# Layer 0 of a two-layer diffusion block: output gates, norms, decay sums and turning in one stage, modulation thirds inside the q,k,v projection, gate spreads inside other stages

## The diff under test

Work is moved between phases and phases are merged; the results are the same.

1. `mla_latents`: the matmuls for the lower and the upper half of the rotary rows alternate, in 2 jobs instead of 4.
2. The three modulation thirds of `mla_norm`, `gdn_norm` and `gdn_cumsum` (24 chunks) are now in `gdn_qkv`: two chunks behind each of the 12 blocks, in banks that this phase did not use.
3. `keep_mla` and `fetch_mla` are no phases any more: the DMAs are issued at the start of `gdn_qkv` and of `gated_norm`, and waited for at the end of these.
4. `gdn_gate_inputs`, `gdn_norm`, `gdn_cumsum` and `gdn_tokens` become one phase, `gdn_prepare`. PE's 12 gate jobs stand between the steps of the norms and the decay sums. The values a,b are computed with their 32 columns as the weights and the tokens moving, and turned by 6 small matmuls. Silu of the gates comes last.
5. The `spread_gate` phases are gone. Their matmuls and copies stand in `gated_norm` (layer 0: both gates, 8 units of 4 matmuls; layer 1: only the latent half of m[2], 2 units) and, for m[5] of layer 1, in `out_norm` (2 units). The layer norm rows are loaded at the start of `gated_norm`.

```diff
-            for rows in (slice(0, ROPE), slice(ROPE, P)):
-                for a, b_ in ALL:
-                    def products(bk, rows=rows, a=a, b_=b_):
-                        for k in range(KB):
+            for a, b_ in ALL:
+                def products(bk, a=a, b_=b_):
+                    for k in range(KB):
+                        for rows in (slice(0, ROPE), slice(ROPE, P)):
                             mm = nc.tensor.matmul(bk[rows, 0:b_ - a], slot(idx, KB, ROPE)[:, k, :], UT[:, k, a:b_],
...
         def mla_norm():
...
-                    if g:
-                        mod.pe_rows(range(KB))
...
         def gdn_qkv():
...
+            mods = [Modulation(l, third, ((4, 5), (6, 7))[i % 2], 18456 + 512 * i, at_once=False)
+                    for i, (l, third) in enumerate(((0, 1), (0, 2), (1, 0)))]
+            for f in range(nblk):
+                if f % 2 == 0:
+                    j = f // 2
+                    idxs.append(chunk(t["even_w_in"][:, j * CW:(j + 1) * CW], KB, CW))
+                    released[idxs[j]] = (cv_full, 2 * j + 2)
+                for k in range(2):
+                    mods[f // 4].add_chunk()
...
                     mm.then_inc(cv_full, 1)
+                    if f % 4 == 1 and f > 4:
+                        mods[f // 4 - 1].pe_turn()
+                    mods[f // 4].pe_rows(range(2 * (f % 4), 2 * (f % 4) + 2))
+                nc.tensor.wait_ge(mod_added, mods[0].n + 1)
+                mods[2].pe_turn()
...
+        def gdn_prepare():
...
+                def gate_job(n):
+                    j, tl = sz_jobs[n]
+                    if tl == 0:
+                        wait_chunk(nc.tensor, i_sz[j])
+                    if n >= 2:
+                        nc.tensor.wait_ge(pj_act, b_ev + n - 1)
+                    for k in range(KB):
+                        mm = nc.tensor.matmul(bank[4 + n % 2][:, 0:CW], UT[:, k, tl * P:(tl + 1) * P], slot(i_sz[j])[:, k, :],
+                                              start=k == 0, stop=k == KB - 1)
...
+                for n in range(3):
+                    chunk_sums(2 * n)
+                    chunk_sums(2 * n + 1)
+                    gate_job(7 + n)
+                    spread_units(range(4 * n + 4, 4 * n + 8))
+                for n in range(3, 6):
+                    chunk_sums(2 * n)
+                    chunk_sums(2 * n + 1)
+                    if n < 5:
+                        gate_job(7 + n)
+                    for i in range(4 * (n - 3), 4 * (n - 3) + 4):
+                        token_rows(i)
...
+                for i in range(8, 12):
+                    token_out(i)
+                nc.scalar.activation(BETA, AB[:, :, 8:16], ACT.Sigmoid).then_inc(cum["sum_exps"], 1)
+                nc.scalar.activation(SZ, SZ, ACT.Silu)
...
+        def gated_norm(l, O, Z, SQ, MIX, tiles, mod=None, fetch=None):
...
+                if fetch:
+                    fetch()
+                for row, src in ((LNG, t["ln_g"]), (LNB, t["ln_b"])):
+                    nc.scalar.dma_start(row, src[l, 0:1, :].to_broadcast([P, D])).then_inc(loaded, 16)
                 nc.scalar.activation(SQ, O, ACT.Square).then_inc(gt_sq, 1)
+                for n, (part, dst, u) in enumerate(spreads):
+                    nc.scalar.wait_ge(bc_full, bb + n + 1)
+                    spread_out(over[n % 6], dst, u)
...
             def pe():
+                for n, (part, dst, u) in enumerate(spreads):
+                    if n >= 6:
+                        nc.tensor.wait_ge(bc_done, be + n - 5)
+                    spread_unit(over[n % 6], l, part, u)
...
-        keep_mla()
         gdn_qkv()
-        gdn_gate_inputs()
-        gdn_norm()
-        gdn_cumsum()
-        gdn_tokens()
+        gdn_prepare()
         gdn_scan()
...
-        fetch_mla()
-        spread_gate(0, 2, BM, 0)
         out_norm(0, lambda k, tl: (MIX0, MIX1)[k // H][:, k % H, tl * P:(tl + 1) * P], list(range(NT)))
-        spread_gate(0, 5, BM5)
...
-        spread_gate(1, 2, BM, 0)
         out_norm(1, lambda k, tl: (MIXN, MIXH)[k // H][:, k % H, (tl - CT) * P:(tl - CT + 1) * P], list(range(CT, NT)))
-        spread_gate(1, 5, BM5)
```

410 lines of the change are left out of this document (234 added, 176 removed).

## What the kernel has to compute

```python
m_lat = split(silu(c) @ w_mod[layer] + b_mod[layer], 6)     # m_ctx the same with c_ctx
u_lat = x * (1 + m_lat[1]) + m_lat[0]
p = u @ w_in                                 # -> q,k,v (1536) | z (512) | a,b (16) | MLA latents (256, 256, 64)
q, k, v = silu(short_conv(p[0]));  q, k = l2norm(q), l2norm(k)
g = -exp(a_log) * softplus(a + dt_bias);  beta = sigmoid(b)     # for 2 directions, 4 heads
o = gated_delta_chunked(q, k, v, g, beta)    # sums of g over chunks of 64 tokens, both directions
mix = [rms(o) * gain * silu(z), mla(p[3:])]
x = layer_norm(ALPHA * x + m_lat[2] * (mix @ w_out))
x = layer_norm(ALPHA * x + m_lat[5] * experts(x * (1 + m_lat[4]) + m_lat[3]))
```

## Where the time went without the edit

| | |
|---|---|
| median of 3 runs | 2858.07 us (2853.58, 2858.07, 2864.16) |
| span of the profiled execution, first to last instruction | 2852.9 us |
| PE busy in the span | 83% |
| mean granted TensorE clock | 0.904 |

### One profiled run, no edit

The page is one execution under the profiler, slowest core; times in us unless marked ns, Lnnn a source line. Parts: engine busy times, 40 slices in busy tenths (PEclk is TensorE's granted clock), DMA queues, the critical chain, the costliest instruction groups (busy, mean ns, idle before and its releaser), DMA issues. The chain is left out here.

```text
span 2852.9 us, 39460 instructions
## 1 busy us (share of the span) xinstructions
PE 2360.7 (83%) x16505; PEld 1258.2 (44%) x16505; DVE 944.9 (33%) x2150; ACT 463.7 (16%) x995; POOL 302.9 (11%) x320
## 2 busy tenths in 40 slices
PE   4888999788779499999999597799555949988896
PEld 2346557477757122222222265557444822222221
DVE  0035341577633311222211304600498242122123
ACT  1214111211121000000000103500442110000000
POOL 0000000132200401111010300000043020000000
PEclk9999998777889699999999699999767869999998
DMA  7310112400042299999999412011102349999995
GB/s 257 142 56 1 52 46 93 188 3 3 3 163 96 98 372 339 347 356 361 362 352 360 159 59 74 16 59 45 45 3 69 118 183 409 409 410 410 410 410 235
DMA packets 165690, 539.84 MB, mean 189 GB/s; under 512 B 14576, under 2 KB 49840, under 8 KB 159152
## 3 DMA queue, kind: packets, MB, share of 16 engines
q1 hardware_dynamic: 149920, 492.93, 45.3%
q0 software_dynamic: 7008, 24.12, 2.9%
q10 hardware_dynamic: 8624, 20.80, 2.1%
HBM read 519.46 MB, written 18.35 MB: 189 GB/s over the span
## 5 line engine op out<-in xcount | busy, mean ns | idle before, releaser
L453 PE MATMUL bank<-arena,ring 128*128 128x384 f32 (+1 forms) x704 | 246.2, 513 | 4.0 <-ACTq L2879 2.8
L2458 PE MATMUL bank<-ring,arena 128*64 128x512 f32 x896 | 212.0, 594 | 13.9 <-DMA ring<-in_moe_w_up_dram 13.9
L2443 PE MATMUL bank<-ring,arena 128*64 128x512 f32 x896 | 218.6, 609 | 5.4 <-DMA ring<-in_moe_w_gate_dram 4.1
L453 PEld LDWEIGHTS bank<-arena,ring 128*128 128x128 f32 x704 | 135.2, 193 | 113.9 <-issue 34.3
L483 PE MATMUL bank<-ring,arena 128*128 128x256 f32 (+1 forms) x800 | 170.4, 375 | 6.9 <-ACTq L2879 6.9
L444 DVE COPY arena<-bank 128x384 f32<-128x384 f32 (+4 forms) x60 | 30.3, 505 | 425.3 <-PE bank L453 233.0
L2688 DVE TENSOR_TENSOR arena<-arena,bank 128x512 f32<-128x512 f32 x32 | 21.9, 685 | 438.8 <-PE bank L2469 315.5
L483 PEld LDWEIGHTS bank<-ring,arena 128*128 128x128 f32 x800 | 151.1, 201 | 26.8 <-ACTq L2879 7.5
L2086 PE MATMUL bank<-ring,arena 128*128 128x256 f32 x640 | 142.2, 385 | 3.7 <-ACTq L2879 3.7
L2503 PE MATMUL bank<-ring,arena 128*64 128x512 f32 x512 | 135.4, 632 | 0.7 <-ACT arena L2590 0.7
L2580 ACT ACTIVATE arena<-bank 128x512 f32<-128x512 f32 x32 | 19.1, 597 | 709.7 <-PE bank L2443 709.7
(11 more groups left out here) (372 smaller groups left out, 3277.2 us busy)
## 6 DMA issues: line engine op xcount, KB each, us to landing
ring<-in_moe_w_gate_dram SPq DMA_DIRECT2D x112, 1024.0 KB, 10.6
ring<-in_moe_w_up_dram SPq DMA_DIRECT2D x112, 1024.0 KB, 11.6
ring<-in_moe_w_down_dram SPq DMA_DIRECT2D x64, 1024.0 KB, 9.0
arena<-in_moe_w_down_dram SPq DMA_DIRECT2D x64, 1024.0 KB, 18.4
ring<-in_w_mod_dram SPq DMA_DIRECT2D x48, 1024.0 KB, 8.1
ring<-in_odd_w_in_dram SPq DMA_DIRECT2D x16, 1024.0 KB, 7.5
arena<-in_moe_w_gate_dram SPq DMA_DIRECT2D x16, 1024.0 KB, 18.7
arena<-in_moe_w_up_dram SPq DMA_DIRECT2D x16, 1024.0 KB, 19.9
```

What stands on the lines that cost most here:

```text
L453: mm = nc.tensor.matmul(bk[:, 0:b_ - a], lhs(k), rhs(k, a, b_), start=k == 0, stop=k == kb - 1)
L2443: mm = nc.tensor.matmul(G_[half(hf), :], xl[:, k, :], columns(g, kk, hf), start=k == 0, stop=k == KB - 1)
L2458: mm = nc.tensor.matmul(U_[half(hf), :], xl[:, k, :], columns(u, kk, hf), start=k == 0, stop=k == KB - 1)
```

## Measured

Faster: a run takes 2.7% less time than it did.

The changed kernel took 2780.15 us (median of 4 runs, 2778.47 to 2788.23) against 2859.35 us of the kernel before in the same session: 0.9725 of its time, 95% interval 0.9706 to 0.9745. Forecast were 2792 us and 2774 to 2810. The profiled execution was the longest of the four, 2788.23 us with a span of 2786.4 us. Against the 2852.9 us of the earlier trace rows that is 66.5 us less, where the medians lie 79 us apart.

A forecast was written before the change was run, and what follows sets the result against it. Stages are serial, each bound by its last engine, PE in the projection and the four stages behind it. Terms sum to 65.6 us off the 2852.9 us span: 2787.3, plus 5.2 for the median, 2792 us, range 2774 to 2810.

The forecast's parts named there:

- Rotary rows: Rotary matmuls of the latents: alternating neighbouring halves run at the same time, 9.6 us saved.
- MLA norm: Norm of the latents: second sums no longer wait behind modulation chunks, so everything behind moves up by 4.4 us.
- MLA store: Store phase ahead of the projection vanishes, 5.1 us, and the projection starts warm, 2.6 us: together 7.7 us saved.
- Modulation in the projection: Chunks added behind the q,k,v projection's blocks, where PE is last, cost 24.4 us, shape changes and turnings included.
- rival 3: Projection waits for modulation chunks to land at five places: 8 to 17 us, total 2801 to 2810 us; chance 0.08.
- Merged stage: Four stages behind the projection become one: 74.1 us of PE plus 6.5 of tail, 80.6 against 124.9, 44.3 us saved.
- rival 2: Merged stage runs partly at the low clock, 2.9 to 16 us more: total 2795 to 2808 us; chance 0.17.
- Gated norm, fetch, spreads of layer 0: Layer 0, gated norm to router: fetch and spread phases go, less a delayed logarithm and cold starts, 12.6 us saved.
- Layer 1: Spread stages of 9.6 and 7.1 us go, less added norm work and a cold router start: net 11.4 us saved.
- the thing that would make it wrong: Sign of failure: the recurrence (scan), whose buffers alone move, changes its length by more than a few us.

The follow-up runs named there:

- kernel kept warm: Changed kernel with matmuls of constants, whose results nobody reads, put into TensorE's pauses in the norm, rotary turns and out_norm: 2779.30 us, ratio 0.9714.
- grouped kernel: Changed kernel with the projection's modulation chunks taken four behind every second block instead of two behind each: 2773.47 us, ratio 0.9696.
- rotary-only: Kernel before the change with only the alternating rotary rows added: 2848.50 us, ratio 0.9967.
- store-and-fetch: Kernel before the change with only the store and fetch of the attention's result moved into the projection and layer 0's gated norm: 2847.43 us, ratio 0.9972.
- kernels kept warm: Changed kernel with constants' matmuls in TensorE's early pauses, 2779.30 us; the same plus gates' Silu applied at once and modulation chunks in fours, 2770.01 us.
- kernel with a filled pause: Changed kernel with 8 matmuls of constants in the 8.3 us pause ahead of the first scan, nothing else: 2792.19 us, ratio 0.9758.

## Review

### Why the prediction was right, and where it was not

Forecast and result differ by 12 us in the median and by 1 us in the span (2787.3 against 2786.4). The second is luck in part: errors of opposite sign met in one profile.

- *Rotary rows*: 9.6 forecast, 9.1 found; the way of reading it off the L581 rows held. What the step left out is that in the kernel before the modulation loads would have eaten half of it; it is worth its full price only because the third (0, 1) moved away.
- *MLA norm*: 4.4 forecast, 2.6 found. The second sums start without waiting for chunks, but after a pause of 6.32 us, and take 4.52 us instead of 2.85; the step took their duration as given. The kernel kept warm confirms the difference.
- *MLA store*: the 2.6 us of the warm start are there (2.4). Of the 5.1 us the profile shows 2.1; the other 3 are the attention's first rounds, which came out fast in the one profile of before alone.
- *Modulation in the projection*: 24.4 forecast; with the warm start 21.8, found 21.1. The 12.38 us from block to block are a block of 10.3 and its two chunks of 2.06; for the loads the step had put 10.3 + 1.9, which leaves out its own changes of shape, and that made no difference. The grouped kernel shows the 0.18 us for a change of shape in a direct way (0.35 us for two). That agrees with the drain that the Trainium skill, "TensorEngine Tiling (Array Packing)", Tiling Modes, states, for which it has no price. No chunk was waited for, so rival 3 is out.
- *Merged stage*: 80.6 forecast, 76.3 found. TensorE is there for 68.0 us instead of 74.1: the shape changes (2.2 us) seem to have been counted on top of rates that already held them, full-width transposes take 12.3 us (6.9 less one of the scan's, and 5.7) instead of 14.2 since they run at the high clock, and neighbouring groups overlap. The other way, the rows of a,b take 4.2 us instead of 2.7, at the low clock behind a pause of 3.63 us. The tail is 8.3 us, not 6.5: three more copies and the three exponentials stand in it. The clock over the stage is 0.95, so rival 2 is out as well, and TensorE's waits for ScalarE add to 0.6 us.
- *Gated norm, fetch, spreads of layer 0*: 12.6 forecast, which is 15.0 for this row (see the table); 18.8 and 15.2 found. The second profile fits. What the two differ by is TensorE's clock in the gated norm. In the changed kernel, and then in the same kernel again:

```profile
733.94 7.41 PE L1618 MATMUL bank<-cst,small 128*128 128x128 f32 x64 [1.86 <-DVEq L2979]
```

```profile
733.25 9.04 PE L1618 MATMUL bank<-cst,small 128*128 128x128 f32 x64 [1.86 <-DVEq L2979]
```

  The spreads take 7.41 or 9.04 us; from their start to the output projection the granted clock is 0.93 or 0.85. ScalarE's logarithm, which stands behind their copies, comes 8.1 or 9.7 us behind the square's start, where the step put 9.9 with its table load; before it came at 6.2. The output projection starts 25.4 or 27.9 us behind the square (the forecast named 28), and its first part loses 1.4 or 2.5 us (forecast 2.4). So the second profile shows the step as it was forecast, and the first one 3.7 us less, by a faster clock. The router's slow start, 2.5 us in the first profile and 1.4 in the second (2.4 forecast), is in the next row. Why the clock differs between two executions of one kernel is not known. The spreads' own stages are worth 24 us in both layers, by the kernel that has them back.
- *Layer 1*: 11.4 forecast, 14.8 and 15.2 found. The gated norm takes 18.2 us to the output projection instead of 18.5, where 1.0 more was forecast; the output projection 70.1 instead of 69.1, where 1.9 was; and the router's first matmuls take 3.6 us instead of 1.92, so its slow start costs 1.7 here, not 2.4, of which 1.0 lies in this row.
- *Not foreseen*: the first scan 6.2 to 7.6 us shorter, the stages with the second scan 6 to 8 us longer than in the one profile of before. In the rotary-only and the store-and-fetch kernels, which have these stages as before, they took 460.4 and 461.9 us, so against those it is 2 to 6 us. The prediction named this as the thing that would make it wrong. The moved buffers don't explain it: VectorE, ScalarE and GpSimd are busy as long as before, and the kernels kept warm, with the same buffers as the changed one, have scans as long as that of before. It goes with TensorE's clock, which alternates between its two levels in the scans (a mean of 0.78 to 0.82 in the first); that its course depends on what ran before is what the groups of lengths suggest, and is not shown beyond that. In layer 1's stages TensorE is busy 273.3 us instead of 266.9, at 0.82 instead of 0.84, with the same instructions.

The sum was thus right to 4 us or so in each term; the 12 us between forecast and median are what one profiled execution can say about a median: this profile of the changed kernel is 8 us above its median, and the span of before lies 5 us under its own, 3 us more than the 1.8 us by which the changed kernel's spans lie under their times. What stays open is what decides the clock in a scan. A fast start alone is not it: the two kernels kept warm in the early stages enter the scan with slow first sums (1.97 us), like the changed kernel, and still have the long scan; the kernel with a filled pause enters with fast ones and has a long scan too. Nor is there a second profile of the kernel before to say how often its attention starts fast.

### What to carry to other kernels

When stages are merged, charge what moves in at the full rate of the engine that is last there, and what leaves at what it took with its waits; here that gave +21.1 and -48.6 us where 21.8 and 44.3 were forecast. Removing an idle stretch or a filler also removes or adds warmth for TensorE in the next stage, so a filler in a pause may not be free to remove, and a step that ends earlier gains only as far as the next load has landed. Judge a step of under 10 us by the start of the stages around it in two profiles, not by the total: here the first scan, with the same instructions, took up to 10 us more or less.

### What the runs showed of the hardware

- Matmuls of constants in a pause, which free no wait, cut the second sums from 4.52 to 2.85 us and the router's first from 3.64 to 1.92; the same trick ahead of the scan won nothing (0.9758 [0.9735, 0.9781] against 0.9732 [0.9714, 0.9750]).
- A stretch of dependent, mostly small steps (the scan) ran at a granted clock of 0.78 to 0.82 and took 213.9 to 224.1 us with the same instructions, and in the two profiles of the changed kernel the length repeats to 1.4 us.
- Changing TensorE from full-width matmuls to 32-column strips and back cost 0.35 us.
- Matmuls of 64 columns for the two halves of the output rows ran side by side when they alternated one by one: 10.54 us for 64 records instead of 19.62.
